# Moving low-part subtractions to GpSimd and reordering the recurrences in the input stage of a two-layer trunk

### Which function is being tuned?

```python
def rglru_sgu_mixer(h, w_in, conv_w, conv_b, w_r, b_r, w_i, b_i, lam, ln_g, ln_b, w_s, b_s, w_out):
    z = h @ w_in                                     # 1024 -> 4 x 512
    a_x, a_g, b_u, b_v = jnp.split(z, 4, axis=-1)
    a_x = causal_dwconv(a_x, conv_w, conv_b)
    y_a = rg_lru(a_x, w_r, b_r, w_i, b_i, lam) * jax.nn.gelu(a_g)
    y_b = spatial_gating(jax.nn.gelu(b_u), jax.nn.gelu(b_v), ln_g, ln_b, w_s, b_s)
    return jnp.concatenate([y_a, y_b], axis=-1) @ w_out

def rg_lru(x, w_r, b_r, w_i, b_i, lam):
    # r, i: sigmoids of block-diagonal products with x
    log_a = -LRU_C * r * jax.nn.softplus(-lam)
    a = jnp.exp(log_a)
    u = jnp.sqrt(-jnp.expm1(2.0 * log_a)) * (i * x)
    # recurrence over the 512 positions: h[t] = a[t] * h[t-1] + u[t]

def spatial_gating(u, v, ln_g, ln_b, w_s, b_s):
    v = layer_norm(v, ln_g, ln_b)
    # in each block of 128 positions and each of 8 groups: mixed = (w_s * mask) @ v + b_s
    return u * mixed
```

### Which lines change?

Ten subtractions go from the vector engine to GpSimd: those that make the low parts of the first two of four tiles of `v`, and of all eight tiles of the output projection's input. GpSimd has them in one queue with its weight splits. On the vector engine the low parts of the last two `v` tiles stand ahead of the first recurrence, and each later recurrence stands one turn earlier, behind the eviction of the gate unit of the turn before. The series that gives the decay rate stands ahead of the first normalisation's statistics; it stood behind the evictions of `v`. ScalarE makes two of the four high parts of the spatial-gating output behind the split of unit 17; all four stood ahead of it.

```diff
 # GpSimd
+            def v_split_lo(n):
+                pool.wait_ge(v_hi, n + 1)
+                nc.gpsimd.tensor_tensor(mxl[:, n], vg[:, n], mxh[:, n], ALU.subtract).then_inc(v_lo, 1)
+
+            def y_split_lo(s):
+                y = Y_ORDER[s]
+                pool.wait_ge(y_hi, s + 1)
+                nc.gpsimd.tensor_tensor(yl[:, y], (rec if y < MT_A else vg)[:, y % MT_A], yh[:, y],
+                                        ALU.subtract).then_inc(y_lo, 1)
...
             split_lo(U_AG0)
-            for c in range(U_SGU, 3 * RAW):
+            v_split_lo(0)
+            v_split_lo(1)
+            split_lo(U_SGU)
+            split_lo(U_AG1)
+            split_lo(U_AG1 + 1)
+            y_split_lo(0)
+            y_split_lo(1)
+            split_lo(U_AG1 + 2)
+            y_split_lo(2)
+            y_split_lo(3)
+            assert U_OUT == 3 * RAW
+            y_split_lo(4)
+            for m in range(1, MT_A):
+                split_lo(U_OUT + m - 1)
+                y_split_lo(4 + m)
+            for c in range(U_OUT + MT_A - 1, 4 * RAW):
                 split_lo(c)
-            with pool.Fori(0, UNITS // RAW - 3) as turn:
+            with pool.Fori(1, UNITS // RAW - 3) as turn:
 # ScalarE
             split_hi(U_AG0 + 3)
-            for s in range(4):
-                split_y(s)
+            split_y(0)
+            split_y(1)
             split_hi(U_SGU + 3)
+            split_y(2)
+            split_y(3)
             gelu_gate(0)
 # vector engine
-            statistics(0)
...
+            decay_rate()
+            statistics(0)
...
             for m in range(MT_A):
                 scaled_out(U_BV + m, vg[:, m])
-            decay_rate()
...
             def v_split_lo(n):
                 dve.wait_ge(v_hi, n + 1)
-                tt(mxl[:, n], vg[:, n], mxh[:, n], ALU.subtract).then_inc(v_lo, 1)
-
-            recurrence(0)
-            v_split_lo(0)
-            v_split_lo(1)
+                tt(mxl[:, n], vg[:, n], mxh[:, n], ALU.subtract).then_inc(v_lo_dve, 1)
+
             v_split_lo(2)
             v_split_lo(3)
+            recurrence(0)
...
             scaled_out(U_AG0, axp[:, 0:T])
-            for s in range(4):
-                y_split_lo(s)
+            recurrence(1)
             gated_product(0)
             for m in range(1, MT_A):
 
                 dve.wait_ge(y_prod, 4 + m)
                 scaled_out(U_AG1 + m - 1, axp[:, 0:T])
-                recurrence(m)
-                y_split_lo(3 + m)
+                if m < MT_A - 1:
+                    recurrence(m + 1)
                 gated_product(m)
-            y_split_lo(3 + MT_A)
 # TensorE
                 if item < 2:
-                    pe.wait_ge(v_lo, 2 * half + 2)
+                    pe.wait_ge(v_lo_dve if half else v_lo, 2)
```

More of the change, by code:

```diff
@@ L225, in trunk @@
             sem(n) for n in ("tr_mm", "ln_var_done", "ln_root", "ln_norm", "ln_affine", "v_hi", "v_lo"))
-        sgu_masked, sgu_mm, sgu_free, gelu_u, gelu_g, y_prod, y_hi, y_lo = (
-            sem(n) for n in ("sgu_masked", "sgu_mm", "sgu_free", "gelu_u", "gelu_g", "y_prod", "y_hi", "y_lo"))
+        v_lo_dve, sgu_masked, sgu_mm, sgu_free, gelu_u, gelu_g, y_prod, y_hi, y_lo = (
+            sem(n) for n in ("v_lo_dve", "sgu_masked", "sgu_mm", "sgu_free", "gelu_u", "gelu_g", "y_prod", "y_hi", "y_lo"))
         up_free, conv_done, silu_done, prod_done, act_hi, act_lo = (
@@ L837, in gated_product @@
                 tt(rec[:, m], rec[:, m], axp[:, 0:T], ALU.mult).then_inc(y_prod, 1)
[L839 to L842, removed]
             for gp in range(GROUPS // 2):
```

### What does the profiler show before the change?

How to read it: one execution, slowest core, us unless ns; L and a number is a source line. 1 busy time by engine, 2 the same in 40 slices (tenths; PEclk the granted TensorE clock), 3 DMA queues, 4 the chain that set the end, 5 groups by cost and what they waited for, 6 DMA issues and landing times.

```text
span 1148.0 us, 15559 instructions
## 1 busy us (share of the span) xinstructions
PE 1116.6 (97%) x5215; PEld 921.9 (80%) x5215; DVE 687.7 (60%) x1091; ACT 430.2 (37%) x658; POOL 521.3 (45%) x401
## 2 busy tenths in 40 slices
PE   7999799999999999999999999999999999999996
PEld 5887588888888888778788888888888888887785
DVE  5879865766666652222667776675766666641113
ACT  5284343332223232323556565544232232232321
POOL 4444563544444445554333323274444444445552
PEclk8998899999999999999999999999999999999998
DMA  8282222332233223323233222132332232232302
GB/s 274 84 257 74 74 92 76 109 109 92 91 97 104 91 92 110 110 94 107 92 101 102 75 90 90 39 110 85 104 105 91 91 104 97 91 106 96 110 19 74
DMA packets 37589, 115.08 MB, mean 100 GB/s; under 512 B 4753, under 2 KB 7441, under 8 KB 37553
## 3 DMA queue, kind: packets, MB, share of 16 engines
q1 hardware_dynamic: 35376, 110.41, 29.2%
q10 hardware_dynamic: 2176, 4.19, 1.2%
HBM read 112.19 MB, written 6.59 MB: 103 GB/s over the span
## 4 chain that ended last, share of the span: by engine, by line
PE 34%; issue 33%; POOL 22%; DVE 1%; POOLq 0%; ACT 0%; DVEq 0%
POOL wl L346 12%; PE bank L1078 11%; PE bank L1079 11%; PE bank L1080 11%; POOL wl L345 10%; DVE x L1071 0%; PE bank L1264 0%; POOLq L343 0%; PE bank L1263 0%; PE bank L1311 0%; POOLq L376 0%; ACT wh L399 0%; PE bank L1303 0%; PE bank L1304 0%; PE bank L1125 0%
## 5 line engine op out<-in xcount | busy, mean ns | idle before, releaser
L345 POOL TENSOR_TENSOR wl<-raw,wh 128x512 fp32r<-128x512 f32 x191 | 253.8, 1329 | 600.3 <-ACT wh L399 600.3
L1078 PE MATMUL bank<-xh,wh 128*128 128x512 f32 x1008 | 397.0, 394 | 6.8 <-DVE xl L695 6.7
L1080 PE MATMUL bank<-xh,wl 128*128 128x512 f32 x1008 | 393.3, 390 | 0.0
L1079 PE MATMUL bank<-xl,wh 128*128 128x512 f32 x1008 | 393.2, 390 | 0.0
L399 ACT ACTIVATE wh<-raw 128x1024 fp32r<-128x1024 f32 x191 | 202.2, 1059 | 364.3 <-PE bank L1080 318.8
L346 POOL TENSOR_TENSOR wl<-raw,wh 128x512 fp32r<-128x512 f32 x191 | 265.5, 1390 | 0.0
L1078 PEld LDWEIGHTS bank<-xh,wh 128*128 128x128 f32 x1008 | 190.0, 188 | 49.4 <-DVE xl L695 7.9
L1080 PEld LDWEIGHTS bank<-xh,wl 128*128 128x128 f32 x1008 | 189.7, 188 | 40.2
L1079 PEld LDWEIGHTS bank<-xl,wh 128*128 128x128 f32 x1008 | 190.1, 189 | 37.9
L1078 PE MATMUL bank<-ah,wh 128*128 128x512 f32 (+1 forms) x357 | 136.2, 381 | 0.0
L1079 PE MATMUL bank<-al,wh 128*128 128x512 f32 (+1 forms) x357 | 134.4, 376 | 0.0
(11 more groups left out here) (195 smaller groups left out, 1114.9 us busy)
## 6 DMA issues: line engine op xcount, KB each, us to landing
raw<-weights SPq DMA_DIRECT2D x191, 512.0 KB, 3.3
bias_scratch<-ext_scratch SPq DMA_DIRECT2D x1, 4096.0 KB, 18.8
bias<-bias_scratch ACTq DMA_DIRECT2D x8, 512.0 KB, 3.6
x<-x_in SPq DMA_DIRECT2D x8, 256.0 KB, 5.9
out<-x SPq DMA_DIRECT2D x4, 384.0 KB, 3.0
raw<-weights SPq DMA_DIRECT2D x2, 256.0 KB, 3.4
out<-x SPq DMA_DIRECT2D x2, 256.0 KB, 2.2
lng<-ln_g SPq DMA_DIRECT2D x1, 256.0 KB, 9.6
```

The source lines that it names most:

```text
L345: nc.gpsimd.tensor_tensor(low[:, 0:FIRST], raw[:, c % RAW, 0:FIRST], high[:, 0:FIRST], ALU.subtract)
L1078: nc.tensor.matmul(dst, w_hi_part, m_hi, start=first, stop=False)
L1079: nc.tensor.matmul(dst, w_hi_part, m_lo, start=False, stop=False)
L1080: return nc.tensor.matmul(dst, w_lo_part, m_hi, start=False, stop=last)
```

### What were the times without the change?

| what | before |
|---|---|
| time, median of 3 runs (lowest to highest) | 1150.55 us (1150.32 to 1150.84) |
| the profiled execution's own time | 1149.86 us |
| its span | 1148.0 us |
| TensorE (PE) busy | 1116.6 us, 97% of the span |
| vector engine (DVE) busy | 687.7 us, 60% |
| ScalarE (ACT) busy | 430.2 us, 37% |
| GpSimd (POOL) busy | 521.3 us, 45% |
| mean granted TensorE clock | 0.986 |

### What was predicted before the run?

GpSimd's queue was to bound the input stage's end: about 8 us gained at the seventh tile, about 1 us from the clock, less 0.5 us, made 8.5 us, so 1142 us, range 1138 to 1146.5.

### What happened to the run time?

About level: a run takes 0.4% less time than it did.

The changed kernel takes 1146.27 us, median of 6 runs (1145.1 to 1147.28), against 1150.69 us before (6 runs): ratio 0.996, 95% interval 0.9949 to 0.9972, that is 4.4 us faster (3.2 to 5.9 us). The profiled execution took 1146.51 us with a span of 1144.7 us; before it was 1149.86 us with 1148.0 us. So the two profiles differ by 3.3 us.

The account below looks back on a forecast made before the run.

Parts of the forecast that it names:

- GpSimd becomes the limit: Input stage's end: fifteen GpSimd instructions from 105.5 at 1.6 us end the seventh low part at 129.5, about 8 us gained.
- this lengthening: Two engines working on SBUF lengthen each other's instructions; GpSimd's were taken at 1.6 us, between 1.29 and 2.10 us.
- a shorter stretch at half clock: Behind TensorE's wait for the seventh tile: the matmul took 0.79 us at half clock; a shorter wait saves about 1 us.
- The decay series: Sixteen small operations of about 0.2 us fit a 4.82 us vector-engine wait, counted at 0 to 0.3 us.
- new waits of TensorE for weight splits: TensorE waits for weight splits queued behind subtractions on GpSimd; 0.5 us together with the decay series.

Follow-up runs that it names:

- the v part: Kernel before with two `v` low parts on GpSimd and two on the vector engine ahead of the first recurrence, y low parts staying: 1148.4 us, ratio 0.998.

### Why was the prediction right, and which step of it failed?

The kernel became 4.4 us faster (1150.69 to 1146.27 us, ratio 0.996, interval 0.9949 to 0.9972), where 8.5 us had been forecast. The direction was right: the last wait of the input stage did end earlier, and the later stages kept what was gained. The time lies inside the range of 1138 to 1146.5 us by 0.2 us only, and that is in part luck, as the limit that the forecast was worked out from was not the one that held.

**The main cause of the gain.** TensorE's last wait in the input stage, for the low part of the output projection's seventh input tile, ended 3.5 us earlier in the profile (134.15 instead of 137.63 us). One reason is that the vector engine reaches the spatial-gating evictions earlier (100.96 instead of 103.16 us; 1.2 us of this lead is left when the seventh tile's product ends): with only the two `v` subtractions moved, and the first recurrence put behind the other two, the kernel took 1148.4 us against 1150.17 us. The other, read from the traces, is that a finished tile's low part no longer waits behind the next turn's eviction and recurrence on the vector engine: from the end of the seventh tile's product to the end of its low part it took 4.3 us before (133.26 to 137.58) and 2.0 us after (132.09 to 134.10). The prediction counted that product to the same turn as the subtraction; by the rows it belongs to the turn before.

**The step that failed: "GpSimd becomes the limit".** The prediction added up fifteen GpSimd instructions of 1.6 us, back to back from 105.5 us, and had the seventh low part ready at 129.5 us, for a gain of 8 us at that wait; it was 3.5 us. The start and the length were right: they ran from 105.93 to 134.10 us, and without the idle time that is 24.3 us, 1.62 us each. But GpSimd's queue alone was not the limit. It stood idle three times, 3.9 us together, until the vector engine's product and ScalarE's copy of it were there. That is nearly the whole distance from 129.5 to 134.1 us. The prediction never worked out when the vector engine would be done with its turns.

**Why the vector engine's turns did not get shorter.** A turn of the vector engine, from one eviction of a gate unit to the next, lost its subtraction and still went from 6.02 to 6.39 us. GpSimd had two large instructions a turn and now has three, and the vector engine's instructions that read two SBUF tiles wait for them. Before, that lengthened the subtraction (1.59 us) and the product (1.76 us); now it lengthens three: the recurrence's multiplication went from 0.69 to 1.83 us, its scan from 1.23 to 2.17 us, and the product still took 1.57 us. With GpSimd's weight splits of the last three turns cut to 8 columns (most of three units' low parts left out) the scan was back at 1.22 us and the product at 0.69 us, the turn took 4.57 us and the kernel 1143.11 us. The Trainium skill, on the page "SBUF — State Buffer" in the section "Who interferes with whom", says that a vector-engine instruction with two SBUF inputs contends with a GpSimd instruction that reads SBUF, and that the port pair which the two engines share is an exclusive lock. This trace agrees: the lengthened scan ended 1.08 us after GpSimd's instruction beside it, where a scan that was not held up took 1.23 us, while an eviction with one input in PSUM kept 0.69 us beside GpSimd (at 113.72 us). The prediction knew of this lengthening, but charged it to GpSimd alone.

**The order on the vector engine cost about 3 us.** The change puts each recurrence but the first one turn earlier, so four of them stand ahead of the seventh tile's product, where three stood before. With the last recurrence put back into its own turn the product started at 127.22 instead of 130.49 us, and the kernel took 1142.96 us, ratio 0.9937, with the same work on GpSimd. That is 7.2 us below the kernel before on the same chip, not far from the forecast. Lighter splits and this order were not run together, so what they give jointly is not known.

**The smaller terms.** About 1 us was to come from a shorter stretch at half clock behind the wait for the seventh tile. It did not: the wait was still 2.07 us, the matmul behind it took 0.79 us again, and from the end of the wait to the first eviction of the output projection it was 7.78 us before and 7.96 us after. The term itself is real: where the recurrence's move back cut the wait to 0.16 us, that stretch took 6.45 us. The decay series, moved into a vector-engine wait of 4.82 us ahead of the first normalisation's statistics, cost next to nothing, as forecast: its seven chained steps took 3.52 us instead of 1.36 us, two GpSimd instructions running beside them, and filled the wait, but the first eviction behind the statistics came only 0.40 us later, of which 0.27 us were there ahead of the series. The new waits of TensorE for weight splits (1.17 us for unit 15, 3.80 us for unit 18) are far larger than the 0.5 us allowed for them and the decay series together. The longer one still cost nothing: with the split of unit 18 made earlier TensorE started the output projection 3.4 us earlier and the kernel took 1146.07 us, as without it.

What stays open: the y part without the v part, the move of the decay series and ScalarE's reordering were not run by themselves. How the 4.4 us divide is read from one part's run and the traces.

### What carries over to other kernels?

Work moved from the vector engine to GpSimd comes off the vector engine's time in full only where its own instructions do not wait for GpSimd's. Here the two `v` subtractions took 2.3 us off and a scaling of `v` beside GpSimd's new subtraction grew by 0.8 us; in the later turns a subtraction that takes 0.69 us alone on the vector engine became one of 1.3 us on GpSimd that the vector engine's multiplication waited for, and the turn got longer. After such a move work out both queues to the last buffer that is waited for, with the instructions of the two engines one after the other, and ask of every item ahead of it whether that buffer needs it; one recurrence that it did not need cost about 3 us (1146.07 and 1142.96 us on one chip). Of several waits of the bottleneck engine the one that ends last decided here: 3.4 us gained at an earlier wait changed nothing.

### What did the runs show of the hardware?

The exclusion shows in the profile as longer busy times, not as idle time: in the turn from 119.30 to 125.69 us the vector engine is shown busy for 6.26 of 6.39 us, with four instructions that took 3.3 us together where none of them was held up by GpSimd. With both queues full the two engines alternated here, one instruction each, so both got longer: the vector engine's product took 0.69 us alone and 1.6 us beside GpSimd, and GpSimd's half of a split took 1.3 us alone and up to 2.2 us beside the vector engine. The scan, which reads two SBUF tiles, was caught by it like the plain two-input operations (1.23 to 2.17 us).
